# A chunked state recurrence on eight cores: output transposes and gate products moved within the chunk steps

## The edit

TensorE issues the output transposes `back(i - 1)` at the end of step i, behind the dense products of place 2, no longer ahead of the numerator. They go to a ring of their own, 'U', number 8, which is the upper half of bank 7; the lower half stays with the keys' transposes. When a later stage takes the whole of bank 7 (ring 'all'), it waits for both halves. VectorE performs the state update ahead of `scaled(i - 1)`, and the gate product of chunk i - 2 stands in step i, where that of chunk i - 1 was; the product of chunk 14 comes after the loop.

```diff
     RINGS = {'all': [0, 1, 2, 3, 4, 5, 6, 7], 'front': [0, 1, 2, 3, 4, 5, 6], 'gates': [7],
-             'dense': [0, 1, 2, 3], 'pair': [4], 'S': [6], 'T': [7]}
+             'dense': [0, 1, 2, 3], 'pair': [4], 'S': [6], 'T': [7], 'U': [8]}
...
-        for bb in ([b, b + 1] if ring == 'pair' else [b]):
+        for bb in ([b, b + 1] if ring == 'pair' or (ring, b) == ('all', 7) else [b]):
...
         def Pb(b):
+            if b == 8:
+                return P[:, 7, 256:512].bitcast(BF16)
             return P[:, b, :].bitcast(BF16)
...
             def back(i):
-                b = bank('T', DVE, 'hT', i)
+                b = bank('U', DVE, 'hT', i)
...
                 inst.then_inc(*PE.up('kv', i))
                 dense(i, 1)
-                if i > 0:
-                    back(i - 1)
                 bank('pair', ACT, 'num', i)
...
                 inst.then_inc(*PE.up('num', i))
                 dense(i, 2)
+                if i > 0:
+                    back(i - 1)
...
                 dense(DENSE[3 * i])
-                if i > 0:
-                    scaled(i - 1)
                 dve.wait_ge(*PE.at('kv', i))
...
                 DVE.table['dve', ('Cst', i)] = DVE.n
+                if i > 0:
+                    scaled(i - 1)
                 dense(DENSE[3 * i + 1])
-                if i > 0:
-                    gated(i - 1)
+                if i > 1:
+                    gated(i - 2)
                 dense(DENSE[3 * i + 2])
...
+            gated(NT - 2)
             for t in range(NR):
```

## What the kernel has to compute

```
step(C, n, m):                       # one chunk
  dmat   = exp(dlog - m_t)           # causal decay inside the chunk
  scores = (q k^T) * dmat
  num    = scores @ v + decay * (q @ C)
  den    = sum(scores) + decay * (q @ n)
  h      = num / max(|den|, exp(-m_t))
  C_new  = cdec * C + (w * k)^T @ v
  n_new  = cdec * n + sum(w * k)
hm = rmsnorm_per_head(h) * mh_norm * sigmoid(o)
```

## Where the time went without the edit

| | us |
|---|---|
| median of 3 runs | 976.71 |
| lowest and highest | 973.94, 981.26 |
| profiled execution | 977.4 |
| its span, core 6, the slowest | 975.8 |
| spans of cores 5 and 1 | 973.3, 972.2 |
| shortest span, core 0 | 963.0 |

### Its profile

How to read it: one execution, slowest core, us unless ns; L and a number is a source line. 1 busy time by engine, 2 the same in 40 slices (tenths; PEclk the granted TensorE clock), 3 DMA queues, 4 the chain that set the end, 5 groups by cost and what they waited for, 6 DMA issues and landing times.

```text
span 975.8 us, 16106 instructions; the slowest of 8 cores (963.0 to 975.8 us)
## 1 busy us (share of the span) xinstructions
PE 850.9 (87%) x5000; PEld 442.9 (45%) x5081; DVE 562.4 (58%) x980; ACT 325.2 (33%) x707; POOL 226.4 (23%) x274
## 2 busy tenths in 40 slices
PE   0697999877777787999899999999999997999993
PEld 0343545533434344445554544545454454454441
DVE  3464234666756557767565765666665642556763
ACT  2433236433334344642221111211111132446552
POOL 1000028644334112110110010101000004264563
PEclk9889999989988899999999999999999999899998
DMA  7750144316135482122153051514118041011111
GB/s 182 185 148 14 33 84 104 110 44 163 42 110 109 144 144 74 44 65 44 45 90 84 23 109 44 130 44 112 41 32 163 1 88 44 20 47 65 68 75 78
DMA packets 18867, 79.15 MB, mean 81 GB/s; under 512 B 2770, under 2 KB 3538, under 8 KB 14562
## 3 DMA queue, kind: packets, MB, share of 16 engines
q0 software_dynamic: 4464, 29.91, 17.1%
q1 hardware_dynamic: 14322, 48.21, 14.9%
HBM read 94.97 MB, written 13.08 MB: 111 GB/s over the span
## 4 chain that ended last, share of the span: by engine, by line
PE 74%; DVE 10%; issue 6%; DMA 5%; ACT 2%; POOL 1%; DVEq 0%; ACTq 0%; POOLq 0%; SPq 0%
PE psum L332 71%; DVE arena L931 2%; DMA arena<-w_in 2%; DMA arena<-sC 2%; DMA arena<-xT 2%; PE psum L529 1%; DVE arena L1060 1%; DVE arena L1028 1%; DVE arena L1027 1%; DVE arena L1079 1%; DVE arena L1140 1%; DMA arena<-w_pp 1%; DVE arena L1045 1%; ACT arena L828 1%; PE psum L485 1%
## 5 line engine op out<-in xcount | busy, mean ns | idle before, releaser
L332 PE MATMUL psum<-arena 128*128 128x512 bf16 (+4 forms) x4347 | 813.9, 345 | 52.2 <-DVE arena L931 19.1
L332 PEld LDWEIGHTS psum<-arena 128*128 128x128 bf16 (+1 forms) x4428 | 400.4, 100 | 435.0 <-issue 87.6
L1128 DVE TENSOR_TENSOR arena<-arena,psum 128x512 f32<-128x512 f32 x240 | 160.3, 685 | 39.1 <-PE psum L332 38.9
L853 ACT ACTIVATE arena<-psum 128x512 f32<-128x512 f32 (+2 forms) x160 | 82.0, 515 | 296.7 <-PE psum L332 283.2
L1165 DVE TENSOR_TENSOR arena<-arena,psum 128x512 bf16<-128x512 f32 (+2 forms) x160 | 92.3, 584 | 132.0 <-ACT arena L853 130.2
L1374 POOL DMA_DIRECT2D arena<-w_down x8 | 4.4, 546 | 284.3 <-DVE arena L1120 153.0
L828 ACT ACTIVATE arena<-arena 128x1024 bf16<-128x1024 f32 x45 | 47.3, 1050 | 56.5 <-POOL arena L1444 48.0
L1444 POOL TENSOR_TENSOR arena<-arena 128x512 f32<-128x512 f32 (+1 forms) x38 | 47.0, 1258 | 15.5 <-DVE arena L1236 15.4
L1140 DVE SCALAR_TENSOR_TENSOR arena<-arena 128x1024 bf16<-128x1024 f32 x30 | 39.4, 1313 | 17.2 <-POOL arena L1393 13.5
L931 DVE SCALAR_TENSOR_TENSOR arena<-arena 128x512 bf16<-128x512 f32 (+3 forms) x64 | 31.9, 570 | 24.3 <-ACT arena L657 24.3
L839 ACT ACTIVATE arena<-psum 128x1024 bf16<-128x1024 bf16 x30 | 30.4, 1016 | 36.1 <-PE psum L529 36.1
(11 more groups left out here) (190 smaller groups left out, 580.6 us busy)
## 6 DMA issues: line engine op xcount, KB each, us to landing
arena<-w_up POOLq DMA_DIRECT2D x8, 1024.0 KB, 10.4
arena<-w_down POOLq DMA_DIRECT2D x8, 1024.0 KB, 9.0
arena<-sC SPq DMA_DIRECT2D x16, 512.0 KB, 4.3
yT<-arena SPq DMA_DIRECT2D x15, 512.0 KB, 2.6
arena<-xT SPq DMA_DIRECT2D x6, 1024.0 KB, 8.1
arena<-xR SPq DMA_DIRECT2D x3, 2048.0 KB, 10.1
arena<-gscr SPq DMA_DIRECT2D x16, 256.0 KB, 3.6
sCo<-arena SPq DMA_DIRECT2D x8, 512.0 KB, 2.7
```

The source lines that it names most:

```text
L332: inst = pe.matmul(out, l, r, start=(i == 0), stop=(i == len(pairs) - 1))
L853: act.activation(out=rtmp[i % 2][:, 0:n], in_=Pf(banks.of('up', fb, fc, tb))[:, 0:n], func=AF.Relu).then_inc(*ACT.up('relu', i))
L1128: dve.tensor_tensor(out=xr(t)[:, hs], in0=xr(t)[:, hs], in1=Pf(banks.of(*key, t, half)), op=ALU.add).then_inc(*DVE.up('out', *key, t, half))
```

## Measured

The changed kernel takes 965.18 us (median of 4 runs; the kernel before, run beside it, 976.65 us). The forecast was 965 us. One of the 4 runs took 1033 us because one die ran disturbed; the comparisons leave such runs out.

The account below looks back on a forecast made before the run. VectorE's order, scaling first and state update second, was taken to end TensorE's idle time in steps 4 to 15. 6.4 + 4.0 − 0.4 + 2.0 = 12.0 us off 977.4, less 0.7, gave 965 us; range 956 to 973.

Parts of the forecast that it names:

- state update ahead of the scaling: VectorE in steps 4 to 15: starting the state update earlier frees the numerator sooner; 6.4 us plus 4.0 us.
- order term: Gain from VectorE's new order in steps 4 to 15: 6.4 us plus 4.0 us, by three kinds of step.
- A: Steps 4, 7, 10, 13: the earlier numerator moves the whole loop; 3.96 us forecast.
- C: Steps 6, 9, 12, 15: VectorE runs nearly through, so only part of the earlier numerator counts; 4.0 us forecast.
- B: Steps 5, 8, 11, 14: the earlier numerator moves the whole loop; 2.42 us forecast.
- everything behind it comes 0.60 us sooner: In C, the state update hides while GpSimd holds the scaling, which ends as before; 0.60 us gained per step.
- clock term: Falls of TensorE's clock in the 8 A and B steps: one or two drop out, 2 us; bounds 0 and 10.6.
- Zero for the transposes: Output transposes at the step's end, 0.38 us each step, cost nothing while TensorE idles later; otherwise 4.6 us.
- 0.4 us for the last gate product: One gate product moves between the last scaling and the first residual sum; costs 0.4 us, 0 at best.
- The slower one: Clock falls twice a step as TensorE stops again at banks VectorE has not emptied; 983 us, chance 0.08.
- rival 2: VectorE is itself the bound and spends the gain, scaling meets the state product, clock gives nothing; 972 us, chance 0.20.
- rival 1: The clock stays up: all 8 falls of A and B vanish; 957 us, chance 0.12.

Follow-up runs that it names:

- e1_dve_order: Kernel before with only VectorE's order changed: state update ahead of the scaling, output transposes and gate product left in place; ratio 0.9988.
- e2_pe_order: Changed kernel with VectorE's old order (scaling ahead of the state update), keeping the moved transposes, half bank and later gate product; ratio 1.000 to the kernel before.
- f1_issues_moved: Changed kernel with GpSimd's two weight-load issues moved, from the sixth step to the fourth and the eleventh to the tenth; ratio 0.9892 to the kernel before.
- e6_scaling_later: Changed kernel with VectorE's scaling one place later, behind the dense work of place 1; ratio 0.9842 to the kernel before.
- after_again: The changed kernel measured again without an edit, in the same rounds as the other runs; 963.43 us, ratio 0.9857 to the kernel before.
- d1_double_transposes: Changed kernel with filler matmuls in TensorE's idle stretch, and each step's four output transposes issued twice; ratio 0.9798 to the kernel before.
- x6_scaling_later_busy: e6_scaling_later with the filler matmuls of x2_after_busy in TensorE's idle stretch; 954.99 us, ratio 0.9777 to the kernel before.
- x3_pe_order_busy: Changed order of TensorE and GpSimd with VectorE's old order, plus eight filler matmuls in each of steps 4 to 15; ratio 0.9899 to the kernel before.
- x2_after_busy: Changed kernel with 4 to 8 unread filler matmuls in TensorE's idle stretch of each of steps 4 to 15; ratio 0.9814 to the kernel before.

## Afterwards

### Why the prediction was right, and where it was not

The total was right: 965 forecast, 965.2 measured. That it came out so exactly is luck: the two largest terms missed by several microseconds in opposite directions.

1. **The bound.** That the 32.9 us ahead of the transposes would not be won, and that the numerator needs the state update anyway, held: 28.8 us of waiting stand there now. What failed is the attribution. The prediction booked the whole gain under "state update ahead of the scaling" and put the transposes' move at zero. `e1_dve_order` shows that VectorE's order without that move brings nothing, `e2_pe_order` the reverse. The expectation of the first run, made from the same reading, fell with it.

2. **The order term was too large: 10.4 us forecast, 6.7 us measured** at the numerator of step 15 (144.8 − 138.1, both without a fall), and 0.9 us of that is given back behind it. By kinds, A and C together brought 6.1 us where 8.0 were forecast (C 7.0 us, of which A gives 0.9 back), and B 0.6 us where 2.4 were. That scaling and state product meet, and that the scaling goes first, was right in step 6 (0.95 us, ending 0.54 us after line 1348). The step that failed is "everything behind it comes 0.60 us sooner": the next instruction, a copy of two columns, was caught by the state product, which the scaling had escaped. The kernel before already showed such a copy caught (0.57 us in its step 5). And in A the prediction took it that the old durations of the scaling fall away. In step 7 it grew to 3.15 us, where the state update ahead of it had also released GpSimd's state product. Of that release, the second thing that waits for the moved instruction, the prediction said nothing. `f1_issues_moved` and `e6_scaling_later` show it from two sides.

3. **The clock term was too small: 2 us forecast, about 5.5 us measured.** The falls cost 156.7 − 144.8 = 11.9 us before and 144.5 − 138.1 = 6.4 us after, up to the numerator of step 15. "A and B lie near the border" was right, but more than one or two of their falls dropped out: 9.8 became 5.2 per core, and a further one just behind the numerator of step 15, on every core before, was gone too. Which ones differs between cores and between executions, and the spread of the cores, 2.3 us before, is 6.3 us after. These are means of eight cores in one execution each; with the execution of `after_again` (143.3) it would be 6.7 us, and from slowest core to slowest core (157.7 and 146.2) it is 4.8 us. Taken on to the first residual sum, order and late product are worth 5.5 us and the clock 6.2 in the mean of the cores, against 10.0 and 2.0 forecast. That C stays fast behind its numerator held on every core. The section HAM oscillation of *TensorE: Matmul & The Clock Gate* of the Trainium skill says that kernels without long idle stretches of TensorE stay at the full clock. `d1_double_transposes` and `x6_scaling_later_busy` agree: their longest waits in these steps are 1.9 and 1.8 us, and the clock never fell there.

4. **Zero for the transposes and 0.4 us for the last gate product.** Both held. The doubled transposes cost nothing, and the late product costs 0.3 us by itself (10.25 to 10.54 us in `x3_pe_order_busy`). That the whole stretch behind numerator 15 grew by only 0.4 us is chance: the order gives back 0.9 us there, and the fall that is gone hides it.

5. **The rivals.** The slower one's mechanism does occur, at the place that it names: ahead of the first products of step 7 TensorE is stopped a second time, 1.46 us, by line 1036 of step 6, and likewise behind the other three C steps. The clock fell at one of these four, behind step 12, on four of the eight cores; step 12-13 took 14.2 us with that fall and without. The other falls became fewer. Of rival 2 the half is true that VectorE spends part of the gain, of rival 1 that falls vanish. Of the signs that would have shown the prediction wrong one came: a scaling that ends after line 1352, in step 7 (225.04 against 223.48). No new wait stands ahead of lines 450 or 1130, and the time from the first residual sum to the end is 628.3 us before and 627.7 after, in the mean of the cores.

### To carry to other kernels

When an instruction waits for two producers that end close together, removing either wait measures as zero; look for the second releaser before an edit is judged by itself. Whoever moves an instruction earlier should list everyone it releases, not only the one meant: here GpSimd's state product was released as well and ran into the next VectorE instructions. And where TensorE idles for 2 to 4 us in every step, a few idle matmuls in the gap are the cheapest test of what the clock costs, and may be kept: they gave 0.9% on the old order and 0.4% on the new.

### What the runs showed of the hardware that was not expected

- **A VectorE instruction can lose to a whole row of GpSimd instructions.** The scaling took 0.68 us free, 0.95 us behind one (step 6), 2.16 us in step 12 and 3.15 us behind three in step 7. Where it was held it ended 0.54 to 0.56 us after the GpSimd instruction's end. With a GpSimd instruction already waiting at its turn, VectorE went first in step 6 and last in step 7, on every core alike; what decides between them stayed open. The Specifications section of the Trainium skill's *GPSIMD Engine Reference* names VectorE instructions with two SBUF inputs, or in a 2-port performance mode, as those that contend; the scaling agrees, and the state update, with one input in PSUM, kept its 0.68 us everywhere. The copy of line 1019 has one SBUF input and was held too, 1.01 us instead of 0.16, and ended within 0.03 us of the GpSimd instruction's end; no run here shows in which mode it ran.
- **A GpSimd instruction that only issues a DMA** (0.65 us) lengthened the VectorE instruction that met the work behind it by up to 2.5 us (3.15 against 0.68 us in step 7), by the way in which the two queues then met.
- **The granted clock at waits of this size.** It fell after one of 2.62 us (step 5, the 15 products behind it 4.88 us), stayed up after 1.69 us in step 6, but also after 2.98 us in step 4 of the same core (3.40 us), so the length of the wait alone does not decide it. Around the second stop behind step 12 it fell on all eight cores of `x2_after_busy` (2.00 us of waiting) and on none of `d1_double_transposes` (1.91 us). One program fell 4 to 7 times per core in the twelve steps, and core 0 six times in one execution and five in the next.
